# Storing a tile's rows in four conditional pieces over a zeroed row buffer

**Profile.** How to read it: one execution, slowest core, us unless ns; L and a number is a source line. 1 busy time by engine, 2 the same in 40 slices (tenths; PEclk the granted TensorE clock), 3 DMA queues, 4 the chain that set the end, 5 groups by cost and what they waited for, 6 DMA issues and landing times.

```text
span 1338.5 us, 20803 instructions
## 1 busy us (share of the span) xinstructions
PE 1131.2 (85%) x7378; PEld 893.0 (67%) x7378; DVE 654.3 (49%) x1445; ACT 442.1 (33%) x970; POOL 610.1 (46%) x673
## 2 busy tenths in 40 slices
PE   5699998999989888898789989999989999999300
PEld 2498896776845555888577777777768777888200
DVE  2607891234155578346647844454443222222398
ACT  0723432233355467327512222222222222222110
POOL 3133333322310442000177766666756677775462
PEclk8799999999899889898999999999999999999755
DMA  7732326654400000331279999999999995322693
GB/s 256 240 89 65 90 81 215 207 151 151 114 10 1 16 2 5 126 131 50 74 251 384 402 393 383 381 397 400 399 390 395 400 381 191 109 98 96 228 368 102
DMA packets 133062, 275.08 MB, mean 206 GB/s; under 512 B 25916, under 2 KB 66040, under 8 KB 132704
## 3 DMA queue, kind: packets, MB, share of 16 engines
q1 hardware_dynamic: 90736, 169.66, 35.8%
q0 software_dynamic: 27968, 52.18, 11.6%
q10 hardware_dynamic: 14256, 51.91, 9.7%
HBM read 280.50 MB, written 63.85 MB: 257 GB/s over the span
## 4 chain that ended last, share of the span: by engine, by line
PE 74%; DVE 9%; issue 6%; DMA 5%; ACT 5%; POOL 1%; DVEq 0%; SPq 0%; POOLq 0%; ACTq 0%
PE bank L1677 26%; PE bank L1688 12%; PE bank L1236 6%; PE bank L1238 6%; PE bank L1237 6%; PE bank L1362 3%; DVE acc L2175 3%; PE bank L1438 2%; DMA w_stage<-in_w_ada 1%; PE bank L1262 1%; PE bank L1482 1%; ACT hf L958 1%; DMA w_gu<-in_w_e_up 1%; PE bank L1418 1%; PE bank L1513 1%
## 5 line engine op out<-in xcount | busy, mean ns | idle before, releaser
L1677 PEld LDWEIGHTS bank<-x_t,w_gu 128*128 128x128 f32 x3168 | 374.3, 196 | 100.3 <-issue 98.9
L1677 PE MATMUL bank<-x_t,w_gu 128*128 128x128 f32 x3168 | 381.7, 280 | 42.9 <-issue 28.8
L890 POOL DMA_INDIRECT x_slots<-h_rows,x_index x256 | 255.5, 998 | 176.3 <-issue 76.8
L1205 ACT COPY out_stage<-bank 128x512 f32<-128x512 f32 x198 | 115.9, 585 | 261.0 <-PE bank L1688 261.0
L1236 PE MATMUL bank<-h_hi,w_hi 128*128 128x288 f32 x608 | 186.6, 307 | 4.1 <-DVE w_lo L570 1.7
L1688 PE MATMUL bank<-w_d,hid 128*128 128x512 f32 x396 | 186.2, 593 | 0.0
L1237 PE MATMUL bank<-h_lo,w_hi 128*128 128x288 f32 x608 | 182.7, 300 | 0.0
L1238 PE MATMUL bank<-h_hi,w_lo 128*128 128x288 f32 x608 | 182.3, 300 | 0.0
L2049 DVE TENSOR_TENSOR hid<-sg,bank 128x128 f32<-128x128 f32 x99 | 28.5, 288 | 301.6 <-PE bank L1677 294.3
L890 POOL DMA_INDIRECT x_slots<-h_rows,more_index x140 | 139.6, 997 | 53.4 <-issue 44.2
L2041 DVE STREAM_TRANSPOSE x_t<-x_slots 128x1024 f32<-128x1024 f32 x99 | 122.7, 1239 | 31.1 <-DMA x_slots<-h_rows,x_index 30.4
(11 more groups left out here) (315 smaller groups left out, 1408.7 us busy)
## 6 DMA issues: line engine op xcount, KB each, us to landing
w_gu<-in_w_e_gate SPq DMA_DIRECT2D x99, 512.0 KB
w_gu<-in_w_e_up SPq DMA_DIRECT2D x99, 512.0 KB
w_d<-in_w_e_down SPq DMA_DIRECT2D x99, 512.0 KB
out_rows<-out_stage ACTq DMA_DIRECT2D x99, 512.0 KB
w_stage<-in_w_ada SPq DMA_DIRECT2D x48, 512.0 KB, 5.9
w_stage<-in_w_in SPq DMA_DIRECT2D x29, 512.0 KB, 4.2
w_stage<-in_w_out SPq DMA_DIRECT2D x8, 512.0 KB, 4.2
x_slots<-h_rows,x_index POOLq DMA_INDIRECT x256
```

The costliest lines, as they stand in the source:

```text
L890: nc.gpsimd.indirect_dma_start(x_slots[:, n % 3, QUARTER * g:QUARTER * g + QUARTER], None, quarters, bass.IndirectOffsetOnAxis(ap=index[:, ...
L1205: nc.scalar.copy(out_stage[:, n % 2, 512 * c:512 * c + 512], bank[4 + 2 * (n % 2) + c][:, :])\
L1677: ins = mm(to, w_gu[:, s, m, k, :], x[:, :, k, :], start=(k == 0), stop=(k == KD - 1))
```

**Old kernel.**

| | before |
|---|---|
| time, median of 3 runs (range) | 1339.65 us (1337.68 to 1345.3) |
| profiled execution: its time / its span | 1340.24 us / 1338.5 us |
| busy: TensorE / VectorE / ScalarE / GpSimd | 1131.2 / 654.3 / 442.1 / 610.1 us |
| mean granted TensorE clock | 0.931 of full speed |
| DMA moved | 275.08 MB, mean 206 GB/s |
| expert stage (first to last issue of a store) | 683.0 to 1250.3 us |

**Reference program.**

```
s = sigmoid(t @ w_router); sel = top 8 of (s + b_router)      # 64 experts, 576 tokens
gates = one_hot(sel) * s / sum(s over sel) * 2.5
out = shared_expert(t)
for each expert e:
    hid = silu(t @ w_gate[e]) * (t @ w_up[e]) * gates[:, e]   # 1024 -> 128
    out = out + hid @ w_down[e]                               # 128 -> 1024
```

**Patch.** After each tile ScalarE loads the tile's token count into a register and issues the store as four pieces of 32 slots, each on the condition that the count exceeds the piece's first slot. A skipped piece still raises the semaphore, so the waits on `out_rows_in` now count 4 per tile. TensorE and VectorE produce the counts (`tile_count`) from the router's choice and, for the overflow tiles, from `over_count`. Since slots that are not stored would hold whatever was in HBM, 18 fills of 2.88 MB each write zeros over all of `out_rows` during attention: eight between the scores of the sparse attention, ten in the first ten `z` steps of the stick-breaking attention. Their source is the first 512 columns of `log_ms`, which VectorE clears once.

```diff
--- before.py
+++ after.py
@@ -34,6 +34,8 @@
 ALL_ROUNDS = NT // 8
 H_FIRST = 2
 MORE_TILE = ALL_ROUNDS - FIRST_ROUNDS + 1
+PIECE = 32
+N_FILLS = 18
 N_TURNS = 10 + 10 + 10 + 6
 ROUTED_SCALE = 2.5
 EPS = 1e-6
@@ -340,6 +342,8 @@
         more_at = la("more_at", [N_EXPERTS, 4])
         more_sel = la("more_sel", [N_EXPERTS, 4, N_MORE])
         more_expert = la("more_expert", [1, 2, N_MORE], I32)
+        tile_count = la("tile_count", [1, N_EXPERTS + N_MORE], I32)
+        over_count = la("over_count", [N_EXPERTS, 4])
         y_slot = la("y_slot", [P, 5, TOP_K])
         y_index = la("y_index", [P, 5, TOP_K], U32)
         y_gate = la("y_gate", [P, 5, TOP_K])
@@ -409,6 +413,7 @@
         over_ready, more_full, more_taken, sel_ready = (
             sem("over_ready"), sem("more_full"), sem("more_taken"), sem("sel_ready"))
         more_spread, more_ready, more_expert_ready = sem("more_spread"), sem("more_ready"), sem("more_expert_ready")
+        count_ready, zeros_ready, filled = sem("count_ready"), sem("zeros_ready"), sem("filled")
         y_index_ready, y_gate_ready = sem("y_index_ready"), sem("y_gate_ready")
         h_rows_out, x_cleared = sem("h_rows_out"), sem("x_cleared")
         gu_in = [sem(f"gu_in{i}") for i in range(3)]
@@ -903,7 +908,7 @@
 
             pool.wait_ge(y_index_ready, 1)
             for i in range(2):
-                pool.wait_ge(out_rows_in[i], 16 * len(range(i, N_TILES, 2)))
+                pool.wait_ge(out_rows_in[i], 16 * SLOTS // PIECE * len(range(i, N_TILES, 2)))
             for i, (t, j) in enumerate(YS):
                 n = tokens(t)[1]
                 if i >= N_GOT:
@@ -975,6 +980,19 @@
             modulated(hf, 0, 0, 0, range(4, KD - 2))
             split_high(1)
             modulated(hf, 0, 0, 0, range(KD - 2, KD))
+
+            zeros = log_ms[:, 0:512]
+            fill_rows = (N_EXPERTS + N_MORE) * SLOTS * 2 // (P * N_FILLS)
+            out_halves = out_rows.rearrange("r (h c) -> (r h) c", h=2).rearrange("(f p r) c -> f p r c", f=N_FILLS, p=P)
+            n_fill = 0
+
+            def fill():
+
+                nonlocal n_fill
+                if n_fill == 0:
+                    act.wait_ge(zeros_ready, 1)
+                act.dma_start(out_halves[n_fill], zeros.unsqueeze(1).broadcast_to([P, fill_rows, 512])).then_inc(filled, 16)
+                n_fill += 1
 
             def evacuate_projection(n):
                 name, j = TILES[n]
@@ -1051,6 +1069,8 @@
                     n, m = keys(t), score_no[step]
                     rows = tokens(t)[1]
                     qk.wait_full(act, step)
+                    if h % 4 == 3:
+                        fill()
                     if m >= 2:
                         act.wait_ge(score_ready, m - 1)
                     qk.take(nc.scalar.activation(bias[0:rows, m % 2, 0:n], score_bank[qk.bank(step)][0:rows, 0:n],
@@ -1096,6 +1116,8 @@
                     nc.scalar.activation(c_sq, o_t[:, MIX["c"] + key[0], :], ACT.Square).then_inc(c_squared, 1)
                 elif kind == "root":
                     i = key[0]
+                    if i == 0:
+                        act.wait_ge(filled, 16 * N_FILLS)
                     act.wait_ge(rstd_ready, 1 + i)
                     act.wait_ge(means_full, 2 + i)
                     step = ("means", i)
@@ -1118,6 +1140,8 @@
                     nc.scalar.copy(h_hi[:, k, :], o_t[:, k, :]).then_inc(h_hi_ready, 1)
                 elif kind == "z":
                     rows, w, u = stick_rows(key), stick_width(key), stick_no[key]
+                    if n_fill < N_FILLS:
+                        fill()
                     act.wait_ge(capped, u + 1)
                     l = l_buf[0:rows, u % 2, 0:w]
                     chain(nc.scalar.activation(l, l, ACT.Exp))
@@ -1201,11 +1225,20 @@
                 for c in range(2):
                     act.wait_ge(down_full, 2 * n + c + 1)
                     if c == 0 and n >= 2:
-                        act.wait_ge(out_rows_in[n % 2], 16 * (n // 2))
+                        act.wait_ge(out_rows_in[n % 2], 16 * SLOTS // PIECE * (n // 2))
                     nc.scalar.copy(out_stage[:, n % 2, 512 * c:512 * c + 512], bank[4 + 2 * (n % 2) + c][:, :])\
                         .then_inc(out_taken, 1)
                 act.wait_ge(out_taken, 2 * n + 2)
-                act.dma_start(out_rows[SLOTS * n:SLOTS * n + SLOTS, :], out_stage[:, n % 2, :]).then_inc(out_rows_in[n % 2], 16)
+                o = n
+                if n == 0:
+                    act.wait_ge(count_ready, 1)
+                if o == N_EXPERTS:
+                    act.wait_ge(count_ready, 2)
+                count = act.value_load(tile_count[0:1, o:o + 1], min_val=0, max_val=NT)
+                for i in range(SLOTS // PIECE):
+                    c0 = PIECE * i
+                    act.dma_start(out_rows[SLOTS * o + c0:SLOTS * o + c0 + PIECE, :], out_stage[c0:c0 + PIECE, n % 2, :],
+                                  cond=count > c0).then_inc(out_rows_in[n % 2], 16)
 
             for n in range(N_TILES + 1):
                 if n < N_TILES:
@@ -1606,7 +1639,10 @@
             ins.then_inc(place_full, 1)
             for t in range(5):
                 n = tokens(t)[1]
-                ins = mm(bank[3][0:N_EXPERTS, 0:1], chosen[0:n, t, :], ones[0:n, 0:1], start=(t == 0), stop=(t == 4))
+                mm(bank[3][0:N_EXPERTS, 0:1], chosen[0:n, t, :], ones[0:n, 0:1], start=(t == 0), stop=(t == 4))
+            for t in range(5):
+                n = tokens(t)[1]
+                ins = mm(bank[3][0:1, 320:320 + N_EXPERTS], ones[0:n, 0:1], chosen[0:n, t, :], start=(t == 0), stop=(t == 4))
             ins.then_inc(more_full, 1)
             for t in range(5):
                 c0, n = tokens(t)
@@ -1658,6 +1694,8 @@
                             ins = mm(to, lists[:, c:c + 32], more_sel[:, q, :], start=(q == 0), stop=(q == 3))
                 ins.then_inc(more_spread, 1)
                 for q in range(4):
+                    mm(bank[3][0:1, 448:448 + N_MORE], over_count[:, q:q + 1], more_sel[:, q, :], start=(q == 0), stop=(q == 3))
+                for q in range(4):
                     ins = mm(bank[3][0:1, 384:384 + N_MORE], expert_key[:, :], more_sel[:, q, :], start=(q == 0), stop=(q == 3))
                 ins.then_inc(more_spread, 1)
 
@@ -1775,6 +1813,7 @@
                 if kind == "norm":
                     if t == 0:
                         dve.wait_ge(rstd_ready, 1)
+                        v.memset(log_ms[:, 0:512], 0.0).then_inc(zeros_ready, 1)
                     else:
                         split_low(dve, v, 0)
                     normed(o_t, hf, 0, range(t, 4 if t == 0 else KD + 1))
@@ -2051,6 +2090,9 @@
             def count_over():
 
                 dve.wait_ge(more_full, 1)
+                v.tensor_copy(tile_count[:, 0:N_EXPERTS], bank[3][0:1, 320:320 + N_EXPERTS]).then_inc(count_ready, 1)
+                for q in range(4):
+                    v.tensor_scalar(over_count[:, q:q + 1], bank[3][0:N_EXPERTS, 0:1], -SLOTS * (q + 1.0), None, ALU.add)
                 for q in range(4):
                     ins = v.tensor_scalar(over[:, q:q + 1], bank[3][0:N_EXPERTS, 0:1], SLOTS * (q + 1.0), None, ALU.is_gt)
                 chain(ins)
@@ -2132,6 +2174,7 @@
                 v.tensor_scalar(more_expert[:, 0, :], found, float(N_EXPERTS), N_EXPERTS - 1.0, ALU.add, ALU.min)\
                     .then_inc(more_expert_ready, 1)
                 v.tensor_scalar(more_expert[:, 1, :], found, 0.0, None, ALU.is_lt).then_inc(more_expert_ready, 1)
+                v.tensor_copy(tile_count[:, N_EXPERTS:], bank[3][0:1, 448:448 + N_MORE]).then_inc(count_ready, 1)
 
             turn_slots(0)
             turn_slots(1)
```

**After the run.** New time over old: 1.0159, so slower.

The changed kernel takes 1359.3 us (median of 10 runs, 1354.13 to 1370.91) against 1339.09 us before (10 runs, 1332.02 to 1346.3): ratio 1.0159, 95% interval 1.0121 to 1.0196. It is 20 us slower; the forecast was 1312 us, in a range of 1296 to 1334 us. The profiled execution took 1360.15 us, its span is 1358.3 us.

The account below looks back on a forecast made before the run. The prediction took the DMA engines, not TensorE, to set the expert stage's pace. It summed 1339.65 - 33 (stores saved) - 1 (last store) + 6 (fills) = 1312 us, range 1296 to 1334 us.

Parts of the forecast that it names:

- the 6 us charged for the 18 fills: Attention: fills fit windows of DMA share 0.29 and 0.03; long ScalarE issues and projections' weights queued behind cost 6 us.
- strongest rival: Stick-breaking loop: ten fills' issues block ScalarE, exponentials stop for 45 us, end at 1350 us; slower had chance 0.07.
- gain of the expert stage: Expert stage, DMA-paced: fewer stored bytes save 0.5 us of 6.0 a tile, over 67 tiles 33 us.
- a chance of 0.07: Whole kernel: the chance given to slower, against 0.88 for faster and 0.05 for same.
- 80 of 128 slots: Expert stage: a first tile stores about 80 of 128 slots in pieces of 32, with about 11 overflow tiles used.
- the 5.5 us a tile of the forecast: Expert stage, first tiles: the DMA-set pace of 6.0 us a tile, less 0.5 us for stores saved.
- the register load and the issues to hide: Expert stage, ScalarE: a register load and four issues per tile hide, as ScalarE is busy 33 of 120 us.
- Skipping the last store: Kernel's end: the last store is skipped, which may gain 1 us.
- The charge for the eight fills among the scores: Scores, 98 to 190 us, DMA share 0.29: eight fills fit; their cost is part of the 6 us for all fills.

**Why the prediction was wrong.**

**The main cause of the outcome.** The change made the kernel 20 us slower (1359.3 us instead of 1339.1 us) because ScalarE issues ten fills of 2.88 MB in the first ten steps of the stick-breaking loop. Undisturbed, that is about one in 2.4 us (30 steps in 73 us), while they drain at 7.7 us each. From the third on, the instruction that issues a fill did not end until the fill issued two before it had landed or was about to (at most 2.5 us before): eight of them held ScalarE for 57.1 us, the exponentials behind them came late, VectorE and TensorE waited, and the loop grew from 72.8 to 115.1 us. With the same ten fills issued by SyncE the loop took 73.9 us and the kernel 1319.6 us; with them on ScalarE at every third step, 73.8 us and 1322.0 us. Both are faster than before (1339.2 us), so the loss is that of ten instructions issued too fast, and not that of the idea.

**The step that failed** is the 6 us charged for the 18 fills, eight among the scores and ten in the loop. The prediction found that they fit, since the loop's window had a DMA share of 0.03, and took the long issues on ScalarE for a small cost. As a sum of bytes that was right: with the fills in it the loop ran at a share of 1.01 to 1.02 and was 1 us longer. But a sum over the window says nothing about when the issues come and on which engine. The demand for bytes (10 x 7.7 = 77 us) had to be held against the 25 us in which they were asked for. In place of the 6 us the loop alone lost 42.3 us. The prediction had named this mechanism as its strongest rival: issues that block ScalarE until the queue drains, 45 us of loss and an end at 1350 us. It sized the loss well; the kernel ended 9 us later, and the smaller gain of the expert stage is most of that. The mistake was to give a slower kernel a chance of 0.07, for which no row spoke: the only issue on ScalarE among the rows was a store's, 0.33 us, and one store came there every 6 us or so.

**How long an issue is.** The Trainium skill, DMA: Bandwidth & Descriptors, "Issuing engines are not separate DMA queues", says that starting DMAs from several engines saves only the sequencer's time to initiate them, which it calls usually small beside the DMA. On the rate the traces agree: 372 GB/s with the fills issued by SyncE, 373 GB/s by ScalarE. That an issue is small does not hold in a burst: 7.4 us for an issue at the median, 7.7 us for the transfer. The Trainium skill, Perfetto Trace Analysis, "What 'DMA-bound' means", takes the issuing engine's DMA slice for descriptor generation and not data movement. The same fill has a slice of 0.54 us at one pace and of 4.8 to 9.5 us at another, and a long one ends about when an earlier fill lands, so most of a long slice is a wait for the queue; the measurement decides.

**Part of the loss is the clock.** In the loop before, the granted clock was 1.00 (2.4 GHz) with TensorE busy 68.0 of 74 us. With the waits it was 0.81 over the stretch, between the two levels of 1.2 and 2.4 GHz, and the same matmuls kept TensorE busy for 81.2 us. With the ten fills issued by SyncE, or at every third step, it was 0.98. How much of the 42 us the waits would have cost at the full clock was not separated.

**The gain of the expert stage was too large by 8 us.** The forecast held that DMA sets the pace at 6.0 us a tile, and that saved store bytes would speed it up by 0.5 us, 33 us in all. The pace fell to 5.63 us, the stage by 25.5 us. The bytes were as forecast. It took 80 of 128 slots as stored in a first tile and 11 overflow tiles as in use; the trace has 77.5 slots (155 pieces in 64 tiles) and 11 overflow tiles with a stored piece. A tile moved 6.0 us x 393 GB/s = 2.36 MB before and 5.63 us x 382 GB/s = 2.15 MB after, 0.21 MB less, which at 393 GB/s is 0.53 us. The mis-sized term is the rate: the engines, just as busy (share 1.02), moved 3% fewer bytes a second, which gives back 0.16 us a tile. It is not only that stores were the quicker traffic: in these windows the weights' queue moved 93.95 MB in 67.7% of the engines' time before and 101.55 MB in 74.4% after, 385 and 379 GB/s.

Why the rate fell was not tested. Splitting alone does not lower it while all bytes are moved: with the fills kept and all four pieces stored the stage took 566.0 us, with one whole store 568.0 us. Two things that the DMA's pace hid before stand close behind it after. TensorE was busy 348.5 of 360 us (331.8 before), 5.45 us a tile, so the 5.5 us a tile of the forecast would have left it almost no idle time. And ScalarE's turn of about 2.7 us a tile made its `sg` late, so that VectorE waited for it 61.0 us in 20 waits of this window, where the trace before lists no such wait. The prediction had taken the register load and the issues to hide; whether they cost some of the missing 8 us is not shown.

**The small terms.** Skipping the last store was to gain 1 us. From the last issue of a store to the end the time fell by 3.2 us, 2.5 us of it in the wait before GpSimd's first gather of stored rows (3.4 us before, 0.9 us after). The charge for the eight fills among the scores was not needed: from the first score to the first step of the loop both traces take 268.7 us, and these fills come two at a time, the pairs 27 to 32 us apart, with issues of 0.54 to 0.66 us.

**What stays open.** The first score came at 98.9 us before and at 106.4 us after, which is 7.5 us of the 20 in this pair of traces. At that point of the program only the 0.5 us of clearing the source of the zeros is new. In the trace after, the chain of waits that ended last stands for 13.5 us in one early load of conditioning weights, from 29.3 us on. The four other kernels with fills, which have the same beginning, came to the first score at 100.0, 102.7, 104.2 and 104.5 us. So most of the 7.5 us varies from run to run, and whether some microseconds are the change's own is not shown.

The kernel with the pieces and no fills at all was not tried, since the rows that no piece writes must hold defined values; nor was a smaller fill.

**What to carry to other kernels.**

Before a DMA is put into the stream of a computing engine, divide its bytes by the rate at which they drain and hold that against the time until the same engine issues the next: here 2.88 MB took 7.7 us, ten issues asked for 2.4 us apart cost 42 us, and issues 7.7 us apart cost 1 us. Bulk transfers with no haste belong on an engine that has nothing else to do in that stretch, or are to be paced by the work around them. A low DMA share of a window tells that the bytes fit, not that the issues do.

**What the runs showed of the hardware.**

- An issue on the hardware queues of ScalarE and SyncE can hold its engine for as long as a transfer. A fill of 1408 rows of 2 KB took 0.54 us to issue while at most one earlier fill had not landed. In a burst, two went in at once (0.5 to 0.7 us and 1.0 to 1.2 us), and each of the others took 4.8 to 9.5 us on ScalarE and 5.4 to 9.2 us on SyncE. On both engines it ended 0.0 to 2.5 us before the fill issued two before it had landed. From issue to landing a fill took 22 to 23 us at the median, the time of about three.
- 372 GB/s of writes beside the loop made it only 1 us longer: 73.9 and 73.8 us instead of 72.8 us.
- A conditional piece of 128 KB cost ScalarE 0.33 us at the median to issue when it was stored (176 of 396 in the changed kernel), and a skipped one about 0.09 us. Four unconditional ones in a row took 0.45 us each at the median.
